# Compacting the list of selected cache rows with a rank split into two digits of 16, in a hybrid decoder step

## The diff under test

The rank of a position is split into a high and a low digit of 16. VectorE writes one-hots of 16 entries for 64 columns in one instruction, in four rounds: the low digit, the high digit, and the low digit multiplied by the page number; ScalarE multiplies the low digit by the offset in the page. One 16x32 matmul per column then adds up the page (32 columns of output: page part and offset part) as a 16x16 table per request. Two VectorE instructions form page x 128 + offset, and eight small DMAs issued by GpSimd spread the tables over the 128 partitions of `sel_i`. The 32 steps of the gate projections that stood between the old matmuls (one in eight) now stand in the rank chain (1, 6, 6 and 3) and four before each round of matmuls. ScalarE takes the result of the first of these two gate groups ahead of the rounds, of the second behind them. The constants and the preparation of `vals` go.

```diff
-        iota_b = sb("iota_b", [P, SEL_S], BF16)
-        coef = sb("coef", [3, 1])
+        iota_b = sb("iota_b", [P, 16])
...
-        vals = QS[:, qs0:qs0 + 384].bitcast(BF16).rearrange("p (c s v) -> p c s v", s=2, v=3)
-        onehot = QS[:, qs0 + 384:qs0 + 896].bitcast(BF16).rearrange("p (r n) -> p r n", r=4)
-        row3 = QS[0:3, qs0 + 896:qs0 + 1408].rearrange("p (r n) -> p r n", r=2)
+        pos_i = pos.bitcast(I32)
+        half_i = wsum_gt.bitcast(I32)
+        r_hi, r_lo = (QS[:, qs0 + 256 * x:qs0 + 256 * x + 256] for x in range(2))
+        page_f = QS[:, qs0 + 512:qs0 + 640]
+        hot_b = [QS[:, x:x + 1536].bitcast(F16).rearrange("p (v n) -> p v n", v=3) for x in (qs0 + 640, 0)]
+        sel_o = QS[0:16, qs0 + 2176:qs0 + 2304].rearrange("p (b n) -> p b n", b=NS)
+        sel_c = QS[0:16, qs0 + 2304:qs0 + 2432].bitcast(I32).rearrange("p (b n) -> p b n", b=NS)
+        off_c = cols[:, 40:42]
...
# GpSimd
             pool.wait_ge(sel_done, 1)
+            for b in range(NS):
+                g.dma_start(sel_i[:, 2 * b:2 * b + 2], sel_c[:, b, :].rearrange("a (p h) -> a p h", h=2)).then_inc(sel_put, 16)
+            pool.wait_ge(sel_put, 16 * NS)
...
# TensorE
             te.matmul(mb[0][:, 0:NS], ones[:, :], srt[:, 0, :], start=True, stop=True).then_inc(rank_ps, 1)
+            gate_part(1)
             pe.wait_ge(rank_in, 2)
             te.matmul(mb[2][:, 0:NS * 17], tri_lt[:, :], srt_pair, start=True, stop=True).then_inc(rank_ps, 1)
             te.matmul(mb[3][:, 0:NS * 17], ones[:, :], srt_pair, start=True, stop=True).then_inc(rank_ps, 1)
+            gate_part(6)
             pe.wait_ge(rank_in, 3)
             te.matmul(mb[2][:, 0:NS * 17], tri_lt[:, :], srt_pair, start=True, stop=True).then_inc(rank_ps, 1)
             te.matmul(mb[3][:, 0:NS * 17], ones[:, :], srt_pair, start=True, stop=True).then_inc(rank_ps, 1)
+            gate_part(6)
             pe.wait_ge(rank_in, 4)
             te.matmul(mb[0][:, 8:8 + NS], ones[:, :], srt[:, 0, :], start=True, stop=True).then_inc(rank_ps, 1)
-
-            for b in range(NS):
-                if b >= 2:
-                    pe.wait_ge(row_sb, b - 1)
-                for c in range(NPG):
-                    e = NPG * b + c
-                    pe.wait_ge(hot, e + 1)
-                    m = te.matmul(mb[1][0:3, 256 * (b % 2):256 * (b % 2) + 256] if b % 2 == 0 else mb[2][0:3, 0:256],
-                                  vals[:, e // 2, e % 2, :], onehot[:, e % 4, :],
+            gate_part(3)
+
+            for g in range(4):
+                gate_part(4)
+                pe.wait_ge(hot_off, 2 * g + 2)
+                for e in range(2 * NPG):
+                    b, c = divmod(NPG * 2 * g + e, NPG)
+                    m = te.matmul(mb[1][0:16, 32 * b:32 * b + 32].rearrange("p (v n) -> p v n", v=2),
+                                  hot_b[g % 2][:, 0, 16 * e:16 * e + 16], hot_b[g % 2][:, 1:3, 16 * e:16 * e + 16],
                                   start=(c == 0), stop=(c == NPG - 1))
-                    m.then_inc(hot_ps, 1)
-                    if e % 8 == 7:
-                        gate_part(1)
-                pe.wait_ge(row_sb, b + 1)
-                for half in range(2):
-                    m = te.matmul(mb[3][:, 2 * b + half:2 * b + half + 1], row3[0:3, b % 2, half * P:half * P + P],
-                                  coef[:, :], start=True, stop=True)
-                m.then_inc(row_ps, 1)
+                m.then_inc(hot_ps, 1)
...
# ScalarE
-            for b in range(NS):
-                act.wait_ge(hot_ps, NPG * (b + 1))
-                if b >= 2:
-                    act.wait_ge(row_ps, b - 1)
-                sc.activation(row3[:, b % 2, :], mb[1][0:3, 0:256] if b % 2 == 0 else mb[2][0:3, 0:256],
-                              ACT.Copy).then_inc(row_sb, 1)
-                if b % 4 == 3:
-                    gate_out_tile(8 + b // 4, gate[0], 1)
+            gate_out_tile(8, gate[0], 1)
+            for g in range(4):
+                act.wait_ge(hot, g + 1)
+                for par_ in range(2):
+                    o4 = hot_b[g % 2][:, 2, :].rearrange("p (c s n) -> p c s n", s=2, n=16)[:, :, par_, :]
+                    sc.activation(o4, o4, ACT.Copy, scale=off_c[:, par_:par_ + 1]).then_inc(hot_off, 1)
+            gate_out_tile(9, gate[0], 1)
...
# VectorE, ahead of the search
-            hi_i = ge[:, 0:P].bitcast(I32)
-            lo_i = ge[:, P:2 * P].bitcast(I32)
-            ve.tensor_scalar(hi_i, pg_i[:, :], 4, None, ALU.logical_shift_right)
-            link(ve.tensor_scalar(lo_i, pg_i[:, :], 15, None, ALU.bitwise_and))
+            ve.tensor_copy(page_f, pg_i[:, :])
             for par_ in range(2):
-                ve.tensor_copy(vals[:, :, par_, 1], hi_i)
-                ve.tensor_copy(vals[:, :, par_, 2], lo_i)
-                ve.tensor_scalar(t1[:, par_:par_ + 1], pm64, 2.0, float(par_), ALU.mult, ALU.add)
-            link(ve.memset(t1[:, 2:2 + P], 0.0))
-            for par_ in range(2):
-                link(ve.tensor_scalar(vals[:, :, par_, 0], t1[:, 2:2 + P], t1[:, par_:par_ + 1], None, ALU.add))
+                ve.tensor_scalar(off_c[:, par_:par_ + 1], pm64, 2.0, float(par_), ALU.mult, ALU.add)
+            link(ve.memset(cols[:, 60:62], 0.0))
...
# VectorE, behind the rank
-            for e in range(NS * NPG):
-                b, c = divmod(e, NPG)
-                if e == 160:
+            p3 = pos_i.rearrange("p (b c) -> p b c", b=NS)
+            h3 = half_i.rearrange("p (b c) -> p b c", b=NS)
+            link(ve.tensor_scalar(half_i, pos_i, 4, None, ALU.arith_shift_right))
+            link(ve.tensor_copy(r_hi.rearrange("p (b c) -> p b c", b=NS), h3[:, :, 0:NPG]))
+            link(ve.tensor_scalar(half_i, pos_i, 15, None, ALU.bitwise_and))
+            link(ve.tensor_copy(r_lo.rearrange("p (b c) -> p b c", b=NS), h3[:, :, 0:NPG]))
+            i16 = iota_b[:, :].unsqueeze(1).broadcast_to([P, 2 * NPG, 16])
+            for g in range(4):
+                e16 = hot_b[g % 2][:, 2, :].rearrange("p (e n) -> p e n", n=16)
+                if g >= 2:
+                    dve.wait_ge(hot_ps, g - 1)
+                link(ve.tensor_tensor(e16, r_lo[:, 64 * g:64 * g + 64].unsqueeze(2).broadcast_to([P, 64, 16]), i16, ALU.is_equal))
+                ve.tensor_tensor(hot_b[g % 2][:, 0, :].rearrange("p (e n) -> p e n", n=16),
+                                 r_hi[:, 64 * g:64 * g + 64].unsqueeze(2).broadcast_to([P, 64, 16]), i16, ALU.is_equal)
+                ve.tensor_tensor(hot_b[g % 2][:, 1, :].rearrange("p (e n) -> p e n", n=32),
+                                 hot_b[g % 2][:, 2, :].rearrange("p (e n) -> p e n", n=32),
+                                 page_f[:, 32 * g:32 * g + 32].unsqueeze(2).broadcast_to([P, 32, 32]), ALU.mult).then_inc(hot, 1)
+                if g == 1:
                     lo(0, G_A + 3)
-                if e >= 4:
-                    dve.wait_ge(hot_ps, e - 3)
-                ve.tensor_scalar(onehot[:, e % 4, :], iota_b[:, :], pos[:, b * (NPG + 1) + c:b * (NPG + 1) + c + 1], None,
-                                 ALU.is_equal).then_inc(hot, 1)
-            dve.wait_ge(row_ps, NS)
-            ve.tensor_copy(sel_i[:, :], mb[3][:, 0:16]).then_inc(sel_done, 1)
+            dve.wait_ge(hot_ps, 4)
+            sp4 = mb[1][0:16, 0:256].rearrange("p (b v n) -> p b v n", b=NS, v=2)
+            link(ve.tensor_copy(sel_o, sp4[:, :, 1, :]))
+            ve.scalar_tensor_tensor(out=sel_c, in0=sp4[:, :, 0, :], scalar=float(P), in1=sel_o, op0=ALU.mult,
+                                    op1=ALU.add).then_inc(sel_done, 1)
             lo(1, G_A + 4)
```

More of the change, by code:

```diff
@@ L239, in build @@
         cnt_part, cnt_all, srch, topk = sem("cnt_part"), sem("cnt_all"), sem("srch"), sem("topk")
-        rank_in, rank_ps, hot, hot_ps, row_sb, row_ps, sel_done = (sem(n) for n in (
-            "rank_in", "rank_ps", "hot", "hot_ps", "row_sb", "row_ps", "sel_done"))
+        rank_in, rank_ps, hot, hot_off, hot_ps, sel_done, sel_put = (sem(n) for n in (
+            "rank_in", "rank_ps", "hot", "hot_off", "hot_ps", "sel_done", "sel_put"))
         kv_in = [sem(f"kv_in{i}") for i in range(3)]
@@ L288, in build @@
         cv_rows = cache_v[0].rearrange("g t n d -> (g t) (n d)")
-        N_CONST = 15
+        N_CONST = 14
         def gate_group(f):
@@ L419, in _ @@
             pool.wait_ge(consts, 5)
-            g.iota(iota_b[:, :], [[1, SEL_S]], base=0, channel_multiplier=0,
+            g.iota(iota_b[:, :], [[1, 16]], base=0, channel_multiplier=0,
                    allow_small_or_imprecise_dtypes=True).then_inc(consts, 1)
             g.memset(eps_c, EPS).then_inc(consts, 1)
[L423 to L427, removed]
             for s in range(31):
@@ L1533, in _ @@
             link(ve.tensor_tensor(rank, rank, gt3, ALU.mult))
-            link(ve.tensor_scalar(pos[:, :].rearrange("p (b c) -> p b c", b=NS), rank, -1.0, None, ALU.add))
             ve.tensor_copy(part, gt3[:, :, NPG]).then_inc(rank_in, 1)
```

(9 more changed lines are left out.)

## The computation

```python
def dsa_sample(q, k, v, q_idx, w_idx, k_idx, layer, cache_k, cache_v, cache_kidx, page_table):
    ...
    scores = jnp.where(causal[None], indexer_scores(q_idx, w_idx, kidx_all), -jnp.inf)
    _, sel = lax.top_k(scores, n_sel)          # n_sel = 256, L = 4096 + 1
    ...
    phys = page_table[b_ix, past_ix // PAGE_SIZE]   # PAGE_SIZE = 128, 32 pages a request
    off = past_ix % PAGE_SIZE
    ...
    k_sel = jnp.where(is_new, k[b_ix, new_ix], cache_k[layer, phys, off].astype(k.dtype))
    v_sel = jnp.where(is_new, v[b_ix, new_ix], cache_v[layer, phys, off].astype(v.dtype))
    return sparse_attend(q, k_sel, v_sel, valid)
```

## Where the time went without the edit

| | |
|---|---|
| time, median of 3 runs | 2085.1 us (2083.73 to 2085.49) |
| span of the profiled execution | 2079.8 us |
| TensorE busy | 1889.3 us (91%) |
| TensorE weight load busy | 1580.6 us (76%) |
| VectorE busy | 936.9 us (45%) |
| ScalarE busy | 599.9 us (29%) |
| GpSimd busy | 223.7 us (11%) |
| chain that ended last | PE 77%, DVE 10%, ACT 5%, POOL 3%, issue 3% |

### Its profile

The page is one execution under the profiler, slowest core; times in us unless marked ns, Lnnn a source line. Parts: engine busy times, 40 slices in busy tenths (PEclk is TensorE's granted clock), DMA queues, the critical chain, the costliest instruction groups (busy, mean ns, idle before and its releaser), DMA issues.

```text
span 2079.8 us, 37817 instructions
## 1 busy us (share of the span) xinstructions
PE 1889.3 (91%) x15676; PEld 1580.6 (76%) x15676; DVE 936.9 (45%) x1971; ACT 599.9 (29%) x1014; POOL 223.7 (11%) x285
## 2 busy tenths in 40 slices
PE   3999989998999999689897899999998859999996
PEld 2888867887888888347775788888887438888885
DVE  4322143214578878774502344444442754552223
ACT  6222244211222222013326422222221153322332
POOL 7400005730000000000040000000000300000000
PEclk9999989989999999799988999999999979999998
DMA  7333332432333333012141211112115615553333
GB/s 213 86 97 101 101 84 66 125 91 67 101 99 86 98 101 101 21 36 62 52 114 46 61 53 53 53 53 58 53 53 151 175 44 154 147 151 115 89 112 152
DMA packets 306377, 191.02 MB, mean 92 GB/s; under 512 B 12383, under 2 KB 293216, under 8 KB 304546
## 3 DMA queue, kind: packets, MB, share of 16 engines
q1 hardware_dynamic: 267046, 153.72, 26.9%
q10 hardware_dynamic: 33588, 23.14, 3.5%
q0 software_dynamic: 5632, 12.59, 2.0%
HBM read 170.59 MB, written 19.03 MB: 91 GB/s over the span
## 4 chain that ended last, share of the span: by engine, by line
PE 77%; DVE 10%; ACT 5%; POOL 3%; issue 3%; SPq 1%; DMA 1%; ACTq 0%; DVEq 0%; POOLq 0%
PE pj L542 59%; POOL UB L453 3%; PE mb L840 2%; PE mb L830 2%; DVE wsp L1286 2%; PE mb L834 2%; PE mb L681 2%; ACT wsp L977 1%; PE pj L784 1%; DVE idx L1371 1%; DVE hT L1309 1%; PE pj L719 1%; PE mb L701 1%; PE mb L892 1%; PE mb L880 1%
## 5 line engine op out<-in xcount | busy, mean ns | idle before, releaser
L542 PE MATMUL pj<-hT,wsp 128*128 128x260 f16 x8832 | 1079.7, 277 | 7.8 <-ACT UA L1000 2.5
L542 PEld LDWEIGHTS pj<-hT,wsp 128*128 128x128 f16 x8832 | 863.5, 99 | 167.5 <-issue 26.6
L1286 DVE SCALAR_TENSOR_TENSOR wsp<-raw,wsp 128x2048 f16<-128x2048 f32 x124 | 284.5, 2294 | 296.3 <-ACT wsp L977 293.5
L542 PE MATMUL pj<-UB,wsp 128*128 128x260 f16 x2304 | 266.2, 275 | 9.0 <-DVE UB L1734 5.8
L977 ACT ACTIVATE wsp<-raw 128x2048 f16<-128x2048 f32 x124 | 236.1, 1904 | 122.0 <-DMA raw<-in_w_pb_dram 86.5
L542 PEld LDWEIGHTS pj<-UB,wsp 128*128 128x128 f16 x2304 | 224.0, 97 | 46.6 <-DVE UB L1734 7.4
L453 POOL DMA_INDIRECT UB<-in_cache_kidx_dram,off_i x128 | 139.7, 1091 | 287.2 <-PE mb L624 229.5
L542 PE MATMUL pj<-UA,wsp 128*128 128x260 f16 x768 | 93.0, 280 | 4.1 <-DVE idx L1764 4.1
L542 PEld LDWEIGHTS pj<-UA,wsp 128*128 128x128 f16 x768 | 76.0, 99 | 18.8 <-issue 5.2
L476 POOL DMA_INDIRECT UA<-in_cache_k_dram,sel_i x16 | 17.5, 1093 | 596.5 <-DVE sel_i L1547 494.3
L1000 ACT ACTIVATE UA<-pj 128x520 f32 (+1 forms) x28 | 16.8, 601 | 220.5 <-PE pj L542 198.5
(11 more groups left out here) (395 smaller groups left out, 1903.2 us busy)
## 6 DMA issues: line engine op xcount, KB each, us to landing
raw<-in_w_in_dram SPq DMA_DIRECT2D x92, 1024.0 KB, 5.7
raw<-in_w_o_dram SPq DMA_DIRECT2D x16, 1024.0 KB, 5.8
idx<-in_state_ssm_dram ACTq DMA_DIRECT2D x32, 256.0 KB, 3.0
raw<-in_w_pa_dram SPq DMA_DIRECT2D x16, 512.0 KB, 4.8
raw<-in_w_pb_dram SPq DMA_DIRECT2D x16, 512.0 KB, 5.9
gates<-kIT ACTq DMA_DIRECT2D x16, 260.0 KB, 2.1
idx<-gates SPq DMA_DIRECT2D x16, 260.0 KB, 2.9
UA<-in_x_prompt_dram SPq DMA_DIRECT2D x4, 1024.0 KB, 10.6
```

What stands on the lines that cost most here:

```text
L542: m = te.matmul(pj[pair][:, half, 0:HALF], wsp[:, slot, ws, k0 + k, :], rhs[:, k, xs, half * HALF:half * HALF + HALF], start=(k == 0 and w ...
L1286: ve.scalar_tensor_tensor(out=wsp[:, slot, 1, :, :].rearrange("p k n -> p (k n)"), in0=raw[:, slot, :, :].rearrange("p k n -> p (k n)"), s ...
```

## Forecast, written ahead of the run

The compaction was taken as a serial stage on the path to the end, paced by TensorE. First one-hots at 863 us, 3.8, 3 x 7 and a tail of 4 put attention at 892 at most, 45 to 51 us earlier: 2036 us, range 2028 to 2047.

## Measured

Faster: a run takes 2.8% less time than it did.

The changed kernel takes 2025.3 us (median of 4 runs, 2019.3 to 2026.1) where the kernel before took 2084.4 beside it: ratio 0.972, 95% interval 0.9705 to 0.9734, 59 us faster. In a later set of runs the same kernel took 2024.9 against 2083.5 (0.9724, 0.9708 to 0.974).

A forecast was written before the change was run, and what follows sets the result against it.

The forecast's parts named there:

- TensorE sets the pace of the old loop, 55 us for the columns and 25 for the gate steps.: Old compaction: TensorE sets the pace, 256 columns cost 55 us and the 32 gate steps 25 us.
- The gate steps in the rank chain delay it by about 2 us.: Rank chain: 16 gate steps queued ahead of matmuls that VectorE waits for delay the chain by about 2 us.
- the sum: Compaction to attention: 863 us for first one-hots, 3.8 for their matmuls, 3 x 7 for other rounds, tail 4; 892 at most.
- One instruction of 1024 elements costs VectorE 1.2 us.: New rounds on VectorE: three instructions of 1024 elements, 1.2 us each, 3.6 us a round.
- A small matmul costs 0.06 us, a round on TensorE 7 us.: New rounds on TensorE: 64 matmuls at 0.06 us plus four gate steps at 0.78 make 7 us, above VectorE's 3.6.
- First one-hots ready at 863 us.: Start of the first round: 856.5 + 1.7 for the rank split + 3.6 on VectorE + 1.2 on ScalarE = 863 us.
- The tail, from the last small matmul to the attention, shrinks from 6 to 4 us.: End of the compaction: the tail shrinks from 6 to 4 us, as the last gate group ends before the last matmuls.
- The eight small DMAs that spread the indices over the partitions don't matter.: Behind the compaction: the DMAs delay only gathers that the attention of the samples needs 100 us later.
- It is not slower unless a small matmul costs over 0.25 us.: Failure case: rounds in series, small matmuls above 0.25 us, 64 us in all, about 2086 us; chance of slower 0.01.
- The range ends at 2028 us.: Whole kernel: lower end of the forecast range 2028 to 2047 us around 2036.
- lower price: New rounds on TensorE: small matmuls at 0.035 us, so attention starts at 886 us.
- The rival: Old compaction: the number of instructions and handshakes is the main cause, not one-hot width; named with the experiments, no chance given.

## Review

### Why the forecast had the mechanism and missed the size

The main cause: the compaction, which gathers the selected positions into the list of indices, is serial and on the path to the end, and with one-hots of 256 entries it took 77.4 us from its first matmul to the written indices. VectorE wrote a one-hot every 0.196 us, 256 times (50 us), TensorE waited for it, and each of the 32 gate steps (six matmuls of the gate projections, put between the others) held the loop up by another 0.66 us, since VectorE could be only four one-hots ahead (21 us); the matmuls that put the eight rows together and one weight half of 2.2 us on VectorE make up the rest. With one-hots of 16 entries VectorE needs three instructions of 1.22 us for 64 columns, 0.057 us a column, and TensorE 0.0266 us a column (64 in 1.70 us). From the end of the search to the attention's first matmul (*the stage*) the kernel took 97.3 us before and 41.5 after, 55.8 of the 59 us.

With the new compaction but its 16 moved gate steps put behind the rank chain (VectorE and TensorE in turns, ahead of the compaction) this stage took 49.9 us; with the old compaction and the steps moved it took 88.6. So the compaction is worth 47 us of the stage (97.3 to 49.9, or 88.6 to 41.5), and the gate steps in the chain's idle time 8 to 9 (97.3 to 88.6, or 49.9 to 41.5); the two add up. The times of the kernels, which scatter by some us, put the placement at 4.6 us (2029.9 to 2025.3) and at 10.7 (2083.1 to 2072.4).

How the 47 us divide between the width of the one-hots and the freedom that large buffers give the two engines was not measured. An estimate from the traces: in the run with four one-hots an instruction an old matmul with its one-hot ready took 0.11 to 0.12 us, so TensorE's own need in the old loop was 256 x 0.11 = 28 us and 25 for the gate steps, with 4 for the rows 57 us, and VectorE's 50 and a weight half of 2. More than four buffers of the old one-hots could thus have given up to 20 us. No run has the old loop with more buffers and its own instruction, nor narrow one-hots with one instruction a column.

Point by point:

- *TensorE sets the pace of the old loop, 55 us for the columns and 25 for the gate steps.* Right as a sum, wrong as a reading. With a gate step behind 16 columns and not 8, the 8 further columns cost 0.195 us each, which is the distance of VectorE's one-hots; a matmul with its one-hot ready needed 0.11 to 0.12. TensorE looked busy, as a matmul's 0.27 us in the trace cover the wait. The forecast doesn't rest on this: the old loop's length was read off and not computed.
- *The gate steps in the rank chain delay it by about 2 us.* Nearly right: from the chain's start to the copy behind it 15.4 us where it took 14.2, 1.2 us. What they give back was in the sum as 16 steps less in the rounds, and had no figure of its own. They also brought the clock up sooner: the mean granted clock was 1.00 from 846.2 to 876.8 us, so in all rounds, where before it was 0.50 until 858.9, and the first 8 old columns with their gate step took 3.28 us and not 2.22.
- *One instruction of 1024 elements costs VectorE 1.2 us.* Right: 1.22 us, worked out from 0.43 us for 264 elements. The Trainium skill, "VectorE: DVE Perf Modes", section on the TRN2 errata, gives (N+151)/0.96 ns for an fp32 add of two tensors: an estimate of 1.22 us for N = 1024. This trace has 1.22 us too, here for comparisons and a product with f16 output.
- *A small matmul costs 0.06 us, a round on TensorE 7 us.* **This step failed**: the term of the sum for the small matmuls was over twice too large, 0.06 us where they cost 0.0266. A round is the work on 64 columns and took 4.5 us: 1.70 for 64 matmuls (3.8 were forecast) and 2.8 for four gate steps (3.1 were forecast, from 0.78 each; in a row they cost 0.70). From the first small matmul to the end of the last 15.5 us passed, where the forecast has 3.8 + 3 x 7 = 24.8. That is 9.3 of the 12.2 us between the attention's start in the sum, 891.8, and the measured 879.6. Issuing each of the small matmuls twice lengthened the stage by 5.8 us, 0.023 a matmul; 0.06 would have been 15. The Trainium skill, "TensorE: Matmul & The Clock Gate", section "Wait — 56ns, not 53.3ns?", puts the least distance of two matmuls' starts at about 25 ns however few their columns; the 0.0266 us here agree, with another weight tile of 16 columns loaded for each. An estimate from it would be 1.6 us a round of 64.
- *First one-hots ready at 863 us.* They were at 860.06, the other 2.9 us. Of these, 1.8 are that the stage began earlier; shorter preparation ahead of the search explains that (1.17 us where it took 3.29; the forecast has 1 us for it, apart from the 863). Some 1 us is that the chain's delay was taken too large.
- *The tail, from the last small matmul to the attention, shrinks from 6 to 4 us.* Right: 4.1 us (875.5 to 879.6), since the evacuation and the high weight half run beside the last 64 matmuls.
- *The eight small DMAs that spread the indices over the partitions don't matter.* Right: the first gather starts 10.1 us after VectorE has written the indices, where it was 0.3, and from the attention's first matmul to the end the kernel takes 1143.0 us where it took 1142.6.
- *It is not slower unless a small matmul costs over 0.25 us.* Not put to the test: it cost a tenth of that.
- *The range ends at 2028 us.* Its lower price, 0.035 us a matmul, gives 886 for the attention's start and 2033 us; 5 more us of room had no term behind them. With the measured 0.0266 and 0.70 us and all else as forecast, the same sum gives 882 us for the attention's start and 2029 us, just inside. The 2.9 us of the first one-hots took the result out of the range.

The rival, that many small instructions and handshakes were the cost and large instructions are the cure, is not settled in full. The old one-hots written four at a time, by a quarter of the instructions, made the kernel 3.1 us slower (2086.2 beside 2083.1), because VectorE then needed 64 x 1.2 us. So large instructions are no cure by themselves in that form. As the edit also raised VectorE's price of an element from under 0.8 to 1.2 ns, it leaves open what handshakes and buffers cost by themselves.

After the change neither engine has much to spare: a fourth instruction of 1.22 us a round on VectorE lengthened the stage by 3.8 us, a second set of matmuls by 5.8.

### What to carry to other kernels

Where a one-hot over many values is multiplied by a matmul, try two digits in its place: here VectorE writes 2 x 16 entries (and two weighted copies, one of them by ScalarE) and not 256, and the matmul of the digits places the value in a 16x16 table. Large instructions came with the narrow one-hots here; large ones at the old width, in the form tried, gave nothing. In a loop where two engines pass each other small pieces, look at the distances of starts on both: a busy TensorE can be waiting for each piece. Serial chains between engines are the place for independent matmuls, as far as they end before the chain needs TensorE: sixteen steps of 0.7 us there cost the chain 1.2 us and shortened the stage by 8 to 9 in all.

### What the runs showed of the hardware that was not expected

Behind a short idle time and a stretch of small matmuls the granted clock fell. In the kernel with the fourth VectorE instruction TensorE idled 2.19 us and then ran 64 matmuls of 32 columns; the four gate steps behind them took 4.4 us and not 2.8. The windows of that kernel (the granted clock is the number behind POOL's count):

```profile
859.60:861.70 2.10, 0.00 (x0) 0.00 (x0) 2.07 (x3) 1.33 (x2) 0.00 (x0) 1.00 0.00 0
861.70:863.40 1.70, 1.69 (x64) 1.67 (x64) 1.67 (x2) 0.00 (x0) 0.00 (x0) 1.00 0.00 0
863.40:867.80 4.40, 4.40 (x28) 3.12 (x24) 4.40 (x4) 1.34 (x2) 0.00 (x0) 0.61 0.01 4
867.80:873.00 5.20, 4.62 (x90) 3.90 (x88) 5.13 (x5) 0.89 (x2) 0.00 (x0) 1.00 0.80 202
```

The clock stayed at its upper level, 2.4 GHz, through the idle time and the small matmuls, and averaged 0.61 of it over the gate steps behind them, so the lower level of 1.2 GHz held for most of them. In the changed kernel, where TensorE waited 0.9 us at most between rounds, all rounds show their gate steps at 2.8 us. With every small matmul issued twice, 128 of them ran for 3.37 us behind a wait of 0.93, and the gate steps behind them took 2.79 all the same: small matmuls alone didn't bring the clock down. Whether the 2.19 us of idle time alone would have was not tried. Nor need the drop have lengthened that kernel: its third round waited 1.08 us for ScalarE after it.
